# Sparse attention probabilities: the transpose of 11 of 16 heads moved from TensorE to VectorE, GpSimd and DMA

### What does this kernel compute?

```python
def nsa_mixer(h, w_in, cmp_pos_k, cmp_w1_k, cmp_w2_k, cmp_pos_v, cmp_w1_v, cmp_w2_v, w_out):
    proj = h @ w_in
    q, kc_raw, vc_raw, ks, vs, kw, vw, g, z = jnp.split(proj, offs, axis=-1)
    gates = jax.nn.sigmoid(g)
    ...
        pc = masked_softmax(sc, (dc >= 0)[None, :, None, None, :])
        o_cmp = jnp.einsum('bqgrc,bcgd->bqgrd', pc, v_cmp)
        ...
        o_slc = jnp.einsum('bqgrnk,bqgnkd->bqgrd', ps, vb)
        ...
        o_win = jnp.einsum('bqgrk,bkgd->bqgrd', pw, vwb)
        return gb[..., 0:1] * o_cmp + gb[..., 1:2] * o_slc + gb[..., 2:3] * o_win
    ...
    y = jax.nn.silu(z) * o
    return y @ w_out

def reference(x, norm_g, ...):
    h = x
    h = h + retention_mixer(rmsnorm(h, norm_g[0]), ret_w_in, ret_w_out)
    h = h + nsa_mixer(rmsnorm(h, norm_g[1]), ...)
    return rmsnorm(h, final_g)
```

### What does the change do?

For 11 heads (`MOVED`: 0, 1, 2, 4, 5, 6, 8, 10, 12, 13, 14) the six large tiles are no longer transposed on TensorE. VectorE writes the scaled probabilities into a buffer `turn`, in which the columns are ordered by quarter of the keys, and transposes it in 32x32 blocks into `turned` (it lies in `stage`). The 12 blocks off the diagonal go from one quarter of the partitions to another by 12 transfers from SyncE's queue, which are put in the program between the loads of the weights; GpSimd copies the four on the diagonal. ScalarE and VectorE then read SBUF and not PSUM for `pT` and `pT_lo`, and do so in the step after the one before. The small tile of compressed probabilities stays on TensorE, as do all tiles of the other five heads. The copy `v_now` is dropped: GpSimd makes the high and low parts of the values from `vs` and `vw` themselves. SyncE's loop over groups is unrolled.

```diff
@@ -39,6 +39,8 @@
 BRANCHES = 3
 CMP_LEN, CMP_STRIDE = 32, 16
 RET_HEADS = 8
+QUADS = 4
+Q = P // QUADS
 NSA_HEADS = 16
 
 
@@ -68,6 +70,8 @@
     FULL = [(NC, NC + P), (2 * NC + P, 2 * NC + 3 * P)]
     CMP_AT = [0, NC + P]
     SCORES = 2 * NC + 3 * P
+    TILES = 6
+    TURN = TILES * P
     assert TT == 2 and DK == 256 and KV == COLS and R * DH == COLS and CG == RING == KPC == 4
 
 
@@ -117,8 +121,7 @@
         mv = sb("mv", [P, TT, 2])
         eps = sb("eps", [P, TT])
         head_rstd = sb("head_rstd", [P, TT])
-        negmax = sb("negmax", [P, TT, BRANCHES])
-        sums = sb("sums", [P, TT, BRANCHES])
+        negmax, sums = bn6[:, :, 0:BRANCHES], bn6[:, :, BRANCHES:2 * BRANCHES]
         factor = sb("factor", [P, TT, BRANCHES])
 
 
@@ -152,7 +155,7 @@
             cmp_prob_place = aside("cmp_prob_place", [P, 112], F32R)
             aside("window_place", [P, 7040 - 3584 - 112])
             vc_parts = aside("vc_parts", [P, G, 112], F32R)
-        arena = sb("arena", [P, 7616])
+        arena = sb("arena", [P, 6144 + TURN + 2 * SCORES])
 
         def piece(at, *dims):
             n = 1
@@ -180,8 +183,10 @@
         silu_zT = piece(4096, R, S)
         y32 = silu_zT
         qhT = piece(5120, R, S)
-        prob = piece(6144, 2, SCORES)
-        v_now = piece(6144 + 2 * SCORES, 4, P)
+        turn = piece(6144, TURN)
+        prob = piece(6144 + TURN, 2, SCORES)
+        turned = stage_row[:, 0:TURN]
+        by_keys = turn.rearrange("p (k t c) -> p k t c", k=QUADS, t=TILES)
         spare = [w[:, SPARE, :, :].rearrange("p k n -> p (k n)") for w in (w_hi, w_lo)]
         pT_lo = [w[:, 0:3 * R * P].rearrange("p (a b) -> p a b", a=3) for w in spare]
         v_now_hi, v_now_lo = [w[:, 3 * R * P:3 * R * P + 4 * P].rearrange("p (a b) -> p a b", a=4) for w in spare]
@@ -239,7 +244,9 @@
         score_psum, score_read, negmax_ready, exp_done = sem("score_psum"), sem("score_read"), sem("negmax_ready"), sem("exp_done")
         recip_done, factor_done, prob_ready = sem("recip_done"), sem("factor_done"), sem("prob_ready")
         pT_psum, pT_ready, pT_low, v_now_ready, pv_psum = sem("pT_psum"), sem("pT_ready"), sem("pT_low"), sem("v_now_ready"), sem("pv_psum")
-        v_now_taken, v_now_rounded = sem("v_now_taken"), sem("v_now_rounded")
+        v_now_rounded = sem("v_now_rounded")
+        spread, turned_done, diagonal_moved = sem("spread"), sem("turned_done"), sem("diagonal_moved")
+        blocks_moved = sem("blocks_moved")
         zT_ready = sem("zT_ready")
         y32_done, nsa_hi_done, nsa_yT_done = sem("y32_done"), sem("nsa_hi_done"), sem("nsa_yT_done")
         tail_done, tail_added, tail_summed = sem("tail_done"), sem("tail_added"), sem("tail_summed")
@@ -317,6 +324,36 @@
             return SCORES_AFTER[g].get(c - 1) if c else SCORES_AFTER[g - 1].get(11) if g else None
 
         FIRST_SCORES = 4 * KV_GROUPS - 3
+        MOVED = tuple(u for u in range(NSA_HEADS) if u % R != R - 1 and u != 2 * R + 1)
+        MOVES = [(a, k) for a in range(QUADS) for k in range(QUADS) if k != a]
+
+        def moved_before(u):
+
+            return sum(m < u for m in MOVED)
+
+        def step_of(g, c):
+
+            return sum(len(nsa_chunks(i)) for i in range(g)) + c
+
+        def turned_in(step):
+
+            if step == -1:
+                return [0]
+            found = [step_of(i, c + 1) for i in range(G) for c in SCORES_AFTER[i]]
+            heads = [R * h[0] + h[1] for i in range(G) for h in SCORES_AFTER[i].values()]
+            return [u for at, u in zip(found, heads) if at == step and u in MOVED]
+
+        def block_from(a, k):
+
+            return turned[Q * a:Q * a + Q, k * TILES * Q:(k + 1) * TILES * Q]
+
+        def block_to(a, k):
+
+            return turn[Q * k:Q * k + Q, a * TILES * Q:(a + 1) * TILES * Q]
+
+        def turned_branch(b):
+
+            return by_keys[:, :, 3 * b:3 * b + 3, :].rearrange("p a t c -> p t a c")
         NSA_TAIL_USES = tuple(u + 3 for u in nsa_uses(G - 1))
 
         def out_projected(g):
@@ -430,6 +467,11 @@
                 for s in range(RING):
                     chunk(KV_Q + i, s, by_rows(s, nsa_in, KPC * s, col))
 
+            def move_blocks(u):
+                sp.wait_ge(turned_done, moved_before(u) + 1)
+                for a, k in MOVES:
+                    sp.dma_start(block_to(a, k), block_from(a, k)).then_inc(blocks_moved, 16)
+
             def sparse(g):
                 for c, kind in enumerate(nsa_chunks(g)):
                     at, s = nsa_q(g) + c // RING, c % RING
@@ -439,12 +481,16 @@
                         chunk(at, s, by_rows(s, nsa_in, KPC * s, g * COLS + COLS))
                     else:
                         chunk(at, s, by_rows(s, nsa_out, (g - 1) * KPC, s * COLS))
-
-            sparse(0)
-            with sp.Fori(1, G - 1) as g:
+                    for u in turned_in(step_of(g, c) - 6):
+                        move_blocks(u)
+
+            for g in range(G):
                 sparse(g)
-            sparse(G - 1)
-            outputs(NSA_TAIL_Q, nsa_out, G - 1)
+            for j in range(CG):
+                chunk(NSA_TAIL_Q, j, by_rows(j, nsa_out, (G - 1) * KPC, j * COLS))
+                for u in turned_in(step_of(G, 0) + j - 6):
+                    move_blocks(u)
+            assert not any(turned_in(step) for step in range(step_of(G, 0) + CG - 6, step_of(G, 0)))
 
             for t in range(TT):
                 for n, (js, scaled_by) in enumerate(STORES[t]):
@@ -496,20 +542,35 @@
 
             def group_values(g):
 
-                if not known(g, 0):
+                if g:
                     pool.wait_ge(pv_psum, g)
+                pool.wait_ge(diagonal_moved, moved_before(R * g) if g else 1)
+                of_group = slice(g * DH, (g + 1) * DH)
                 for b, v in enumerate((vs, vw)):
-                    ins = pool.tensor_copy(v_now[:, 2 * b:2 * b + 2, :], v[:, :, bass.ds(g * DH, DH)])
-                ins.then_inc(v_now_taken, 1)
-                pool.wait_ge(v_now_taken, g + 1)
-                pool.tensor_copy(v_now_hi, v_now).then_inc(v_now_rounded, 1)
+                    ins = pool.tensor_copy(v_now_hi[:, 2 * b:2 * b + 2, :], v[:, :, of_group])
+                ins.then_inc(v_now_rounded, 1)
                 pool.wait_ge(v_now_rounded, g + 1)
-                pool.tensor_tensor(v_now_lo, v_now, v_now_hi.bitcast(F32), ALU.subtract).then_inc(v_now_ready, 1)
-
+                for b, v in enumerate((vs, vw)):
+                    ins = pool.tensor_tensor(v_now_lo[:, 2 * b:2 * b + 2, :], v[:, :, of_group], v_now_hi[:, 2 * b:2 * b + 2, :].bitcast(F32), ALU.subtract)
+                ins.then_inc(v_now_ready, 1)
+
+            def move_diagonal(u):
+
+                pool.wait_ge(turned_done, moved_before(u) + 1)
+                for a in range(QUADS):
+                    ins = pool.tensor_copy(block_to(a, a), block_from(a, a))
+                ins.then_inc(diagonal_moved, 1)
+
+            pool.wait_ge(rstd_done, 2)
+            move_diagonal(0)
             pool.wait_ge(v_taken, 2)
             pool.wait_ge(cmp_ready, 2)
             for g in range(G):
                 group_values(g)
+                pool.wait_ge(v_now_ready, g + 1)
+                for u in MOVED:
+                    if u and u // R == g:
+                        move_diagonal(u)
             pool.wait_ge(pv_psum, G)
             pool.dma_start(final_gain, final_g.rearrange("(o d) -> o d", o=1).to_broadcast([P, D])).then_inc(gain_in, 16)
             for t in range(TT):
@@ -709,9 +770,17 @@
                     head_exps(0, 0)
 
             def take_pT(g, r):
-                act.wait_ge(pT_psum, R * g + r + 1)
+                u = R * g + r
+                act.wait_ge(pT_psum, u + 1)
+                if u in MOVED:
+                    act.wait_ge(blocks_moved, 16 * len(MOVES) * (moved_before(u) + 1))
+                    act.wait_ge(diagonal_moved, moved_before(u) + 1)
                 for b in range(2):
-                    act.copy(pT[:, b, :, r * P:(r + 1) * P], side[b][:, 0:3 * P].rearrange("p (a b) -> p a b", a=3))
+                    to = pT[:, b, :, r * P:(r + 1) * P]
+                    if u in MOVED:
+                        act.copy(to.rearrange("p t (a c) -> p t a c", a=QUADS), turned_branch(b))
+                    else:
+                        act.copy(to, side[b][:, 0:3 * P].rearrange("p (a b) -> p a b", a=3))
                 act.copy(pTc[0:64 + 3 * NC, r * P:(r + 1) * P], side[1][0:64 + 3 * NC, 3 * P:4 * P]).then_inc(pT_ready, 1)
 
             def prepare(g, c):
@@ -744,6 +813,9 @@
                         taken = z_at(g) + 1, 4 * q + 8, nsa_uses(g)[0] + 2
                     if not known(g, 0) or c:
                         prepare(g, c)
+                    probs = PROBS_AFTER[g]
+                    if c - 1 in probs and R * g + probs.index(c - 1) in MOVED:
+                        take_pT(g, probs.index(c - 1))
                     if taken:
                         take_low(*taken, range(3))
```

(40 more changed lines are left out.)

### What does the profiler show before the change?

How to read it: one execution, slowest core, us unless ns; L and a number is a source line. 1 busy time by engine, 2 the same in 40 slices (tenths; PEclk the granted TensorE clock), 3 DMA queues, 4 the chain that set the end, 5 groups by cost and what they waited for, 6 DMA issues and landing times.

```text
span 1218.9 us, 16067 instructions
## 1 busy us (share of the span) xinstructions
PE 1210.9 (99%) x6186; PEld 1027.8 (84%) x6186; DVE 741.1 (61%) x907; ACT 559.5 (46%) x726; POOL 46.4 (4%) x55
## 2 busy tenths in 40 slices
PE   9999999999999999999999999999999999999997
PEld 8888888888888888888888888888888888888886
DVE  6654564465465465464464467565456688787886
ACT  6743343343343343343344346433354467374554
POOL 0100000000000000000000010000000000000000
PEclk9999999999999999999999999999999999999999
DMA  9965555555555555555555575655543454454532
GB/s 310 376 216 179 173 194 185 172 188 191 172 182 195 173 177 199 175 174 199 177 173 194 185 237 195 218 185 185 182 164 104 138 174 158 158 168 139 172 105 103
DMA packets 130158, 223.82 MB, mean 184 GB/s; under 512 B 7248, under 2 KB 40544, under 8 KB 129728
## 3 DMA queue, kind: packets, MB, share of 16 engines
q1 hardware_dynamic: 128096, 215.90, 53.2%
q0 software_dynamic: 1728, 7.10, 1.7%
q10 hardware_dynamic: 288, 0.18, 0.0%
HBM read 221.06 MB, written 2.10 MB: 183 GB/s over the span
## 4 chain that ended last, share of the span: by engine, by line
PE 98%; issue 1%; DVE 0%; ACT 0%; POOLq 0%; POOL 0%; DVEq 0%
PE acc L1199 23%; PE acc L1173 15%; PE acc L1175 15%; PE acc L1174 15%; PE acc L1200 12%; PE side L1173 2%; PE side L1175 2%; PE side L1174 2%; PE side L1364 2%; PE acc L1230 1%; PE side L1435 1%; PE side L1389 1%; PE side L1274 1%; PE acc L1234 1%; PE side L1309 0%
## 5 line engine op out<-in xcount | busy, mean ns | idle before, releaser
L789 DVE TENSOR_TENSOR w_lo<-w_raw,w_hi 128x2048 fp32r<-128x2048 f32 x153 | 350.4, 2290 | 316.3 <-ACT w_hi L527 315.2
L527 ACT CAST w_hi<-w_raw 128x2048 fp32r<-128x2048 f32 x153 | 291.8, 1911 | 312.6 <-PE acc L1175 202.4
L1199 PE MATMUL acc<-hT,w_hi 128*128 128x512 f32 x1216 | 431.0, 399 | 0.0
L1200 PE MATMUL acc<-hT,w_lo 128*128 128x256 f32 x1216 | 339.8, 279 | 0.0
L1199 PEld LDWEIGHTS acc<-hT,w_hi 128*128 128x128 f32 x1216 | 228.2, 188 | 53.7 <-issue 0.6
L1200 PEld LDWEIGHTS acc<-hT,w_lo 128*128 128x128 f32 x1216 | 229.3, 189 | 0.7
L1173 PE MATMUL acc<-w_hi,hT 128*128 128x512 f32 x480 | 187.6, 391 | 0.0
L1175 PE MATMUL acc<-w_hi,hT 128*128 128x512 f32 x480 | 187.0, 389 | 0.0
L1174 PE MATMUL acc<-w_lo,hT 128*128 128x512 f32 x480 | 186.8, 389 | 0.0
L1173 PE MATMUL acc<-w_hi,yT_hi 128*128 128x512 f32 x320 | 125.7, 393 | 0.0
L1175 PE MATMUL acc<-w_hi,yT_lo 128*128 128x512 f32 x320 | 124.6, 389 | 0.0
(11 more groups left out here) (218 smaller groups left out, 1089.8 us busy)
## 6 DMA issues: line engine op xcount, KB each, us to landing
w_raw<-in_ret_w_in SPq DMA_DIRECT2D x180, 512.0 KB, 4.3
w_raw<-in_nsa_w_in SPq DMA_DIRECT2D x112, 512.0 KB, 4.3
w_raw<-in_ret_w_out SPq DMA_DIRECT2D x64, 512.0 KB, 4.5
w_raw<-in_nsa_w_out SPq DMA_DIRECT2D x32, 512.0 KB, 4.6
w_raw<-in_ret_w_in SPq DMA_DIRECT2D x23, 256.0 KB, 4.6
res<-in_x SPq DMA_DIRECT2D x2, 1024.0 KB, 11.4
arena<-in_nsa_cmp_w_k POOLq DMA_DIRECT2D x1, 2048.0 KB, 11.4
arena<-in_nsa_cmp_w_v POOLq DMA_DIRECT2D x1, 2048.0 KB, 10.4
```

Source lines behind the costliest of these rows:

```text
L527: act.copy(w_hi[:, s, :, :], w_raw[:, s, :, :]).then_inc(hi_done, 1)
L789: dve.tensor_tensor(w_lo[:, s, :, :], w_raw[:, s, :, :], w_hi[:, s, :, :].bitcast(F32), ALU.subtract).then_inc(lo_done, 1)
L1199: pe.matmul(parts[m][:, :], w_hi[:, slot, i, w], hT[:, k, :, :], start=(k == 0), stop=False)
L1200: ins = pe.matmul(parts[m][:, 0:S], w_lo[:, slot, i, w], hT[:, k, 0, :], start=False, stop=(k == KT - 1))
```

### What were the times without the change?

| | |
|---|---|
| time, median of 3 runs | 1221.31 us (1220.66 to 1221.42) |
| profiled execution | 1220.75 us, span 1218.9 us |
| TensorE (PE) matmuls | 1210.9 us busy, 99% |
| VectorE (DVE) | 741.1 us, 61% |
| ScalarE (ACT) | 559.5 us, 46% |
| GpSimd (POOL) | 46.4 us, 4% |
| chain that ended last | PE 98%, issue 1% |
| granted TensorE clock | 0.999 |
| DMA | 223.82 MB, mean 184 GB/s |

### What was expected?

TensorE was taken to bound the kernel where the change acts, busy 40 of 40 us. From 1221.3 us, 7.3 saved and 1.5 given back made 1215.5 us, with a range of 1213.5 to 1221.5 us.

### What happened to the run time?

The edit cost 2.2% of the run time.

The changed kernel takes 1248.41 us (1247.99 to 1248.81, 4 runs) against 1221.37 us, a ratio of 1.0224 with a 95% interval of 1.021 to 1.0237: 27 us slower, where 6 us faster was forecast and the range ended at 1221.5 us.

A forecast was written before the change was run, and what follows sets the result against it.

The forecast's parts named there:

- The gain: On TensorE's chain: six large transposes fewer per head, 0.66 us each head, 7.3 us saved over 11 heads.
- The turned blocks about 9 us after the transpose: On SyncE's queue: 12 transfers at 0.37 us, 4.5 us of issuing per head, plus 4.2 us to landing.
- This about fits: At ScalarE's read one step later: blocks arriving after about 9 us were set against a chunk of 6.6 us.
- here and there: At ScalarE's read of the turned blocks: it would wait only occasionally, with VectorE late behind it.
- The 1.5 us given back: On TensorE, at the next head's small transpose: waits of some tenths, 1.5 us in all added to the time.
- The way to the other side: Blocks queue behind weights, landing 4.2 us later; TensorE waits 11 us in all: 1225 us; slower by over 0.2%: 0.14.
- VectorE's load: On VectorE: one 768-column transpose per head, 0.9 to 1.2 us, 10 to 13 us in all, staying below 38 of 40 us.

### Why was the prediction wrong?

- **The main cause.** SyncE issues 12 transfers for each of the 11 heads one after another, 0.63 us apart, and the last lands 1.84 us after its own issue began: 8.75 us after VectorE's transpose in the head that was followed. ScalarE, whose instructions run in a fixed order, stands at the read of the turned blocks for 68.5 us in all, and VectorE and TensorE come late behind it. With the transfers and the wait for them taken out, everything else kept, the kernel took 1216.53 us and not 1248.41: the wait for the transfers costs 32 us.
- **The gain, 0.66 us of the chain for six transposes and 7.3 us in all: right.** Without the wait, TensorE was busy for 6.9 us less in the stretch of the heads and for 0.5 us less ahead of it, where head 0's transposes lay.
- **The turned blocks about 9 us after the transpose: right in sum, wrong in its terms, which is luck.** Predicted were 4.5 us of issuing, by the 0.37 us of a weight transfer, and 4.2 us to landing. Measured were 6.9 us to the start of the last issue and 1.8 us from there to landing. The smaller transfer landed sooner and was issued more slowly (0.59 us for 24 KB).
- **"This about fits": the step that failed.** The 9 us were set against a chunk's 6.6 us, which they exceed by 2.4 us even so, and what counts is when ScalarE reaches the read. With the transfers taken out it was there at 936.1 us, 4.3 us after a transpose that ended at 931.8 us, so blocks that take 8.75 us come too late for it. In the changed kernel ScalarE waited for every one of the 11 heads, not "here and there". That standstill is harmless only up to a point: with six of the twelve transfers ScalarE waited 1.9 us per head and the kernel took 1216.9 us, as without any; with nine, 4.3 us per head cost 12 us (1228.73 us); with all twelve, 6.2 us per head cost 32 us.
- **The 1.5 us given back for some tenths of waiting at the next head's small transpose: the term that was mis-sized.** The lateness doesn't stay with one head. ScalarE behind its wait copies `stage` and makes the exponentials, VectorE needs both for the next head, and its transpose starts the next 12 issues. With the transfers taken out two transposes followed each other after 15.45 us, in the changed kernel the same two after 17.79 us. TensorE stood still for 23.6 us in the stretch of the heads, against 2.5 us without the wait.
- **A term that was missing: the clock.** After TensorE stood still, the granted clock fell. Three windows of the changed kernel (us, busy us of PE, PEld, DVE, ACT, POOL, granted clock, DMA share, GB/s): in two of them TensorE is busy for only 2.59 and 1.90 us, and the clock is below full in the first and in the one right after the other:

```profile
1025.00:1030.00 5.00, 2.59 (x9) 2.27 (x10) 4.49 (x12) 4.97 (x7) 1.50 (x1) 0.72 0.69 262
...
1035.00:1040.00 5.00, 1.90 (x11) 1.43 (x10) 1.13 (x4) 2.50 (x7) 0.00 (x0) 1.00 0.58 181
1040.00:1045.00 5.00, 5.00 (x16) 3.96 (x15) 3.69 (x6) 4.99 (x15) 0.00 (x0) 0.66 0.49 146
```

  The pieces of the chain in the last window show the two levels, 2.4 GHz before and 1.2 GHz after, by the time of one 512-column matmul:

```profile
1040.60 0.23 PE acc L1267
...
1041.53 0.43 PE acc L1267
```

  TensorE was busy for 261.8 us with as many matmuls as took it 250.8 us at full clock with the transfers taken out: 11.0 us more. Read in windows of 1 us over the whole stretch, the granted clock falls in five places, which together make 17.1 us at the lower level; work done there takes twice as long, so the clock explains some 8.5 of the 11.0 us. The other 2.5 us were not traced. One part of them is that the first matmul after a wait overlaps with none before it: that at 1039.44 us took 0.47 us of the chain, at full clock, in place of 0.23. The stretch grew by 23.6 us of idle time, plus 11.0 of longer work, less 6.9 saved, which is 27.7 us; the parts are defined so that they add up, and the sum is no check on them.
- **The way to the other side: its first link was wrong, its second right.** It said that the blocks would queue behind a weight transfer, and that ScalarE and VectorE would then hold up each next head, for 11 us. The blocks didn't queue behind the weights; they landed in 1.8 us at the median and 3.1 at most. In a kernel where SyncE issued as many small transfers and nobody waited for them, the time was 1216.42 us. But that ScalarE and VectorE would hold up each next head is what happened, at 34.6 us of idle and slower TensorE in place of the 11 us given.
- **VectorE's load was a small matter.** The block transpose takes 0.98 us, as estimated, 10.8 us in all. With the transfers taken out, TensorE was left with 2.5 us of waits for VectorE at two heads.

With four of the twelve issued by GpSimd, and nothing left out, the same work took 1222.56 us against 1220.88 us before. The Trainium skill ("DMA: Bandwidth & Descriptors", section "Issuing engines are not separate DMA queues") says that starting DMAs on several engines saves only the time to initiate them, "which is usually small relative to the DMA itself". The first half agrees with this run: GpSimd's four landed in 1.7 us and SyncE's eight in 1.8 us at the median, as before, and only the series of issues got shorter. The second doesn't hold here, where initiating took 0.59 us of each transfer's 1.8 us and twelve in a row took 7.5 us. A version with four wider transfers in place of the twelve gave no time, so whether those would be issued faster stays open. Whether a read placed one step later would hide the twelve was not tried.

### What carries over to other kernels?

Price work that is moved off the bottleneck by its latency from producer to reader, and set it against the moment at which the reading engine arrives in its own order, not against the length of a step. Count small transfers on one queue as a series: the issues before the last, times the distance from one to the next (here 11 times 0.63 us), plus one landing from the start of the last issue (1.84 us). Then see whether the reader starts the next round. In such a ring lateness above the slack is paid in every round, here in part at 4.3 us per head and nearly whole from there to 6.2 us. A bottleneck engine made to wait can lose more than the wait: here the lower clock cost some 8.5 us on top of 23.6 us of idle time.

### What did the runs show of the hardware?

A transfer of 24 KB between partitions held SyncE for 0.59 us at the median, longer than one of 512 KB of weights (0.37 us in the kernel before, 0.47 in the changed one), at times 1.6 us; from GpSimd it was 0.50 us. The 24 KB ones landed in 1.8 us (1.7 to 3.1), with the weights beside them. With 132 small ones per execution that nobody waited for, SyncE still delivered the weights in time. A copy of 32 partitions x 192 elements on GpSimd had a median of 345 ns, with some up to 2316 ns: the four of head 0 took 1.49 us together, those of every other head 3.4 to 4.4 us. During the four of head 0 VectorE ran scalar multiplications, during those of the next head the 2.25 us subtraction that makes `w_lo`; no run separates the two.
